# F16 rows of the feed-forward result on GpSimd, and two native units in F1 instead of four

## What was changed

`f_16` is made by GpSimd, ahead of the low part of the same pair, and no longer by VectorE. The units 0 and 8 of F1 are native, where units 0, 5, 10 and 15 were; the other 14 are split. VectorE's relu waits for ScalarE's squares two pairs back, which it did by way of `square_16`.

```diff
-F1_NATIVE = (0, 5, 10, 15)
+F1_NATIVE = (0, 8)
...
             for p in range(KF // 2):
                 pool.wait_ge(f_done, p + 1)
+                pool.tensor_scalar(f_16[:, 2 * p:2 * p + 2, :], two_rows(f, p), F16_MAX, -F16_MAX, ALU.min, ALU.max).then_inc(f_16_done, 1)
                 low(f_hl[:, 2 * p:2 * p + 2], two_rows(f, p), f_lo_done)
...
-            def square_16(p):
-                dve.wait_ge(f_done, p + 1)
-                to_f16(f_16[:, 2 * p:2 * p + 2, :], two_rows(f, p), f_16_done)
-
             for p in range(KF // 2):
...
-                if p:
-                    square_16(p - 1)
                 if p in SPLIT_PAIRS:
                     dve.wait_ge(summed, KD + SPLIT_PAIRS.index(p) + 1)
+                if p >= 2:
+                    dve.wait_ge(f_done, p - 1)
                 dve.scalar_tensor_tensor(out=two_rows(relu, p), in0=source, scalar=0.0, in1=over_tiles(inverse_rms, 2),
                                          op0=ALU.max, op1=ALU.mult).then_inc(relu_done, 1)
...
             for _ in low_parts(FIRST["F2"] - 2):
                 pass
-            square_16(KF // 2 - 1)
             for _ in low_parts(FIRST["F2"] - 1):
                 pass
```

## What the kernel has to compute

```python
hf = _rmsnorm(x, g_ffn)                                  # x: tokens x 1024
x = x + jnp.square(jax.nn.relu(hf @ w_ff1)) @ w_ff2      # w_ff1 1024 x 4096, w_ff2 4096 x 1024
```

## Where the time went without the edit

| what | value |
|---|---|
| median time | 302.2 us |
| profiled execution: its time / its span | 302.73 us / 301.0 us |
| TensorE busy (matmul) | 286.6 us, 95% |
| VectorE busy | 254.5 us, 85% |
| ScalarE busy | 165.2 us, 55% |
| GpSimd busy | 85.8 us, 28% |
| granted TensorE clock, mean of the slowest core | 0.986 |
| moved by DMA | 87.16 MB, mean 290 GB/s |

### Profiler output for the unedited kernel

The page is one execution under the profiler, slowest core; times in us unless marked ns, Lnnn a source line. Parts: engine busy times, 40 slices in busy tenths (PEclk is TensorE's granted clock), DMA queues, the critical chain, the costliest instruction groups (busy, mean ns, idle before and its releaser), DMA issues.

```text
span 301.0 us, 6602 instructions; the slowest of 8 cores (297.1 to 301.0 us)
## 1 busy us (share of the span) xinstructions
PE 286.6 (95%) x2634; PEld 281.4 (93%) x2634; DVE 254.5 (85%) x572; ACT 165.2 (55%) x302; POOL 85.8 (28%) x91
## 2 busy tenths in 40 slices
PE   8799999999999999699999999999999999999792
PEld 8699999999999998689999999999999999999791
DVE  1559979999889948999589789999999999963974
ACT  3412213122146817389254795868688788854473
POOL 1027988900000001500046370362626001112000
PEclk9999999999999999979999999999999999999798
DMA  7999999999999999999968999999999999992001
GB/s 172 302 330 313 288 294 319 354 320 357 315 324 331 336 351 273 326 324 342 321 210 296 287 295 347 323 333 305 345 334 347 319 343 332 346 337 114 0 3 72
DMA packets 13711, 87.16 MB, mean 290 GB/s; under 512 B 1648, under 2 KB 2416, under 8 KB 3824
## 3 DMA queue, kind: packets, MB, share of 16 engines
q1 hardware_dynamic: 12240, 83.70, 84.4%
q10 hardware_dynamic: 1440, 3.04, 3.5%
HBM read 85.13 MB, written 1.60 MB: 288 GB/s over the span
## 4 chain that ended last, share of the span: by engine, by line
PE 70%; DVE 13%; DMA 9%; ACT 4%; POOL 1%; issue 1%; DVEq 0%; ACTq 0%
PE acc L412 33%; PE acc L437 24%; PE acc L445 12%; DMA weights_ring<-weights_in 6%; DVE w_lo L916 6%; DMA x<-x_in 3%; ACT w_hi L603 2%; DVE sq L804 1%; DVE gb L927 1%; DVE m L972 1%; DVE gb L930 1%; PE aux L470 1%; ACT xg_hl L693 0%; POOL xg_hl L773 0%; DVE m L969 0%
## 5 line engine op out<-in xcount | busy, mean ns | idle before, releaser
L916 DVE SCALAR_TENSOR_TENSOR w_lo<-weights_ring,w_hi 128x1024 f16<-128x1024 f32 x80 | 99.5, 1281 | 2.7 <-ACT w_hi L603 2.7
L412 PE MATMUL acc<-h,weights_ring 128*128 128x132 f32 (+1 forms) x832 | 100.1, 280 | 0.0
L412 PEld LDWEIGHTS acc<-h,weights_ring 128*128 128x128 f32 x832 | 99.3, 189 | 0.0
L603 ACT ACTIVATE w_hi<-weights_ring 128x1024 fp32r<-128x1024 f32 x80 | 79.7, 1046 | 14.7 <-DMA weights_ring<-weights_in 9.1
L864 DVE SCALAR_TENSOR_TENSOR conv<-glu,taps,conv 128x128 f32<-128x128 f32 x240 | 64.5, 345 | 0.0
L437 PE MATMUL acc<-f_hl,w_hi 128*128 128x264 f32 x256 | 35.1, 290 | 0.0
L437 PE MATMUL acc<-xg_hl,w_hi 128*128 128x264 f32 x224 | 35.1, 300 | 0.0
L752 POOL TENSOR_TENSOR glu<-lin,sig 128x158 f32<-128x158 f32 x8 | 28.2, 3519 | 23.1 <-ACT lin L624 23.1
L437 PEld LDWEIGHTS acc<-f_hl,w_hi 128*128 128x128 f32 x256 | 32.2, 189 | 0.0
L437 PEld LDWEIGHTS acc<-xg_hl,w_hi 128*128 128x128 f32 x224 | 30.0, 196 | 0.0
L773 POOL TENSOR_TENSOR f_hl<-f,f_hl 128x264 fp32r<-128x264 f32 x16 | 20.7, 1292 | 32.2 <-ACT f L707 32.2
(11 more groups left out here) (129 smaller groups left out, 349.7 us busy)
## 6 DMA issues: line engine op xcount, KB each, us to landing
weights_ring<-weights_in SPq DMA_DIRECT2D x77, 1024.0 KB, 16.5
weights_ring<-first_tiles_in SPq DMA_DIRECT2D x4, 512.0 KB, 9.8
v_out<-vn ACTq DMA_DIRECT2D x1, 792.0 KB, 11.1
wm<-ws_t_in ACTq DMA_DIRECT2D x1, 512.0 KB, 10.6
bs_p<-bs_p_in ACTq DMA_DIRECT2D x1, 512.0 KB, 20.0
x<-x_in SPq DMA_DIRECT2D x1, 324.0 KB, 3.3
x<-x_in ACTq DMA_DIRECT2D x1, 324.0 KB, 8.3
y_out<-m SPq DMA_DIRECT2D x1, 264.0 KB, 2.1
```

Source lines behind the costliest of these rows:

```text
L412: last = pe.matmul(bank(j, n), w, operand(k), start=k == 0, stop=k == depth - 1)
L603: act.activation(high, raw, ACT.Copy, scale=UP).then_inc(w_hi_done, 1)
L916: dve.scalar_tensor_tensor(out=lower, in0=raw, scalar=UP, in1=high.bitcast(F32), op0=ALU.mult, op1=ALU.subtract).then_inc(w_lo_done, 1)
```

## Timing with the edit

The edit cost 1.7% of the run time.

The changed kernel took 307.7 us (median of nine executions, 306.75 to 308.5), the kernel before 302.5 us beside it (eight executions): a ratio of 1.0169 with a 95% interval of 1.0148 to 1.019. It is 5.2 us slower. On a second chip, beside the experiments, it was 305.3 us against 299.2 us, 1.0201 (1.0185 to 1.0216). The changed kernel and those of the last two experiments also ran on a third chip where all kernels, the one before too, were granted a mean clock of only 0.84 to 0.86 on their slower cores (335.2, 330.5 and 335.3 us, against 337.2 us before), and nothing is read from those times.

The account below looks back on a forecast made before the run. TensorE, never idle in F1, was taken to set the time there, with VectorE almost as full. The terms, -1.1 + 0 to 2 + about 1, came near +0.8 us: 303.0 us, range 300.6 to 307.5 us.

Parts of the forecast that it names:

- Two units turned from native to split give TensorE 1.1 us back: In F1, split units take TensorE 3.01 us against 3.57 native; two give 1.1 us back if nothing else ends last.
- VectorE gets 1.6 us more work: In F1, VectorE loses 16 conversions, about 4.5 us, and gains two reductions and two `w_lo` pairs, about 6.1 us.
- GpSimd and VectorE keep each other out: In F1, a second GpSimd instruction per pair costs VectorE 0.2 to 0.4 us in each of 16 pairs, 3 to 6 us.
- Part of it is hidden: In F1, `w_lo` is made about 3 us ahead of use, so VectorE's lag adds only 0 to 2 us.
- F2's start costs about 1 us: At F2's start, the last split unit's results come later by a reduction and a GpSimd conversion; TensorE waits about 1 us.
- The strongest way to end slower: Each GpSimd instruction costs VectorE 0.8 us, 13 us more, some 8 unhidden: 310 us; slower by over 2% had chance 0.12.

Follow-up runs that it names:

- the last two experiments: Against the changed kernel: GpSimd's F1 instructions cut to 8 of 132 columns, 1.0017 of before; native units 0 and 15, not 0 and 8, 1.0275.

## Afterwards

### Why the prediction was wrong

The prediction was 303.0 us, 300.6 to 307.5, and the time was 307.7 us. It called the change nearly neutral; it costs 5.2 us. The main cause is that the change fills VectorE beyond TensorE's pace and adds GpSimd instructions that shut VectorE out and are shut out by it. The last rows of F1's result so come 4.9 us later, counted from F1's first relu (50.67 against 45.74 us), and TensorE waits 3.0 us for them at F2's start. With GpSimd's instructions cut to 8 of 132 columns (the rest is zero, filled once) and VectorE's and TensorE's programs as in the changed kernel, the loss shrank from 2.0% to 0.17% (ratio 1.0017, interval 1.0007 to 1.0027).

- **Two units turned from native to split give TensorE 1.1 us back.** Right. With GpSimd's instructions cut short, F2 began 1.4 us earlier than before the change, counted from F1's first relu, and 1.2 us earlier counted from TensorE's first split product of F1 (45.60 us behind it against 46.83). In the changed kernel waits for `w_lo` more than took it back, and F2 began 0.5 us later.
- **VectorE gets 1.6 us more work, the 16 conversions that leave it counted as 4.5 us.** Mis-sized. The conversion stood between a reduction and the relu that needs its result. From the start of the reduction to the start of relu it was 204.12 - 203.30 = 0.82 us with the conversion between, and 203.56 - 202.83 = 0.73 us without. It saved 0.09 us in each of 12 split pairs and 0.21 us in four native ones, 1.9 us in all; the same sum then gives 4.2 us more work, not 1.6.
- **GpSimd and VectorE keep each other out, and the second GpSimd instruction makes this grow; 3 to 6 us of VectorE's time.** Right in mechanism. VectorE's last relu came 3.2 us later with GpSimd's full instructions than with the cut ones, and a split pair took 3.56 us instead of 3.36. That is the whole loss, though. The kernel before had lost about 1.5 us of it already, in two pairs of `w_lo` that took 3.12 us each instead of 2.35. What the change added, which is how the sum used the term, is about 1.7 us, under the 3.
- **Part of it is hidden, as `w_lo` is made about a unit ahead, so TensorE loses 0 to 2 us by it.** Near for `w_lo`: by the starts of TensorE's products it lost 1.75 us in F1 and 0.6 us in F2's first tile, 2.4 us in all. But the term priced VectorE's lateness only where `w_lo` is used.
- **F2's start costs about 1 us, for one more reduction and one more conversion.** This is the step that failed. It counted the two instructions that the last pair gets, and not that the pair's relu comes as late as VectorE is behind: its start moved by 3.8 us (47.2 against 43.4 us from the first relu), and nothing made ahead covers that. Behind it the path through ScalarE and GpSimd grew by another 1.1 us, about one `w_lo`, as the second GpSimd instruction waits for its own turn. The wait was 3.0 us, not 1. It doesn't need the last unit to be split: with it native again, and unit 8 split, TensorE still waited 2.5 us there, and the time was 1.0275 of before.
- **The clock was not in the sum.** On the profiled core it was granted at 0.56 and 0.81 for 5.9 us behind the wait, which cost 1.7 us. It fell on six of the eight cores.

Summed up on the profiled core, by the starts of TensorE's products: -1.23 us by the pace, +1.75 and +0.62 for `w_lo`, +3.04 for the wait at F2's start, +0.26 as TensorE took up its work behind it, +1.66 for the clock, together 6.10 us. So much later F2 ended, counted from F1's first relu (94.94 against 88.84 us).

The time grew by less, 5.2 us, because the cores differ. Behind F2 TensorE waits 1.9 us once more, in both kernels. In the kernel before, the clock fell behind that wait on all eight cores, and from F2's end to the program's end it was 25.4 to 25.8 us. In the changed kernel the clock stayed at 1.00 there on four cores, and it was 23.9 to 24.3 us. The slowest core, the profiled one, was not one of them (25.4 us, as before), but it had reached F1 1.1 us earlier than the profiled core of the kernel before. Cores of one execution lie 4 us apart there in both kernels (first relu at 182.3 to 186.7 us before, 182.2 to 186.4 us after), so this 1.1 us is no effect of the change that these profiles can show.

The strongest way to end slower, GpSimd's instructions costing VectorE 13 us and a time of 310 us, named the mechanism but let it act through VectorE's time alone. The other direction cost more: with only the native units changed, a GpSimd subtraction stood 7.90 us behind VectorE's `w_lo`, and the kernel took 1.0399 of the time before.

Left open: why a waiting GpSimd instruction sometimes gets in between two `w_lo` and sometimes stays out through six of them, and why the clock falls behind the same wait on some cores and not on others.

### What to carry to other kernels

Moving work from VectorE to GpSimd frees little where VectorE's other instructions have two inputs in SBUF and GpSimd reads SBUF too: ask where each GpSimd instruction will wait, and what it will hold up. An instruction that fills the gap between a producer and its consumer on the same engine costs less than its length (0.09 us here for one of 0.28 us), so moving it away saves less too. When an engine behind the critical one gets fuller, price its lateness at each place where a stage must end before the next can go on, not only where its prefetched work is used, and add the lower clock that can follow a wait of TensorE. Read what a wait costs from the starts of the work around it, and on every core: the idle time named in the profile was 1.2 us where the starts showed 1.75.

### What the runs showed of the hardware

- A GpSimd subtraction of 128x264 took 0.76 us free, 1.72 us behind one `w_lo`, and 7.90 us behind six without a gap; one of 128x16 took 0.22 us free and 1.19 us behind one.
- The order of GpSimd's two instructions alone changed VectorE's pair of `w_lo` from 2.56 to 2.91 us.
- After TensorE was busy 2.03 us of 5.06, its granted clock was 0.56 for the next 2.28 us and 0.81 for 3.59 us. In the same execution, with the same wait of 3.0 us on all eight cores, the clock fell on six and stayed at 1.00 on two.
- Behind a wait of 1.7 us (GpSimd's instructions cut to 8 columns) the clock fell on one core of eight, to 0.62 for 4.48 us, and stayed at 1.00 on seven. Behind a wait of 0.8 us (only the f16 rows moved) it stayed at 1.00 on all eight.
